# One key tile for both groups, a gather ring of twelve rows and the wait at the gather, in a hybrid decoder block

**Trace summary.** How to read it: one execution, slowest core, us unless ns; L and a number is a source line. 1 busy time by engine, 2 the same in 40 slices (tenths; PEclk the granted TensorE clock), 3 DMA queues, 4 the chain that set the end, 5 groups by cost and what they waited for, 6 DMA issues and landing times.

```text
span 3692.7 us, 39821 instructions
## 1 busy us (share of the span) xinstructions
PE 2463.4 (67%) x13292; PEld 1110.6 (30%) x13292; DVE 2453.6 (66%) x5312; ACT 762.5 (21%) x1916; POOL 2368.6 (64%) x2146
## 2 busy tenths in 40 slices
PE   7889936756575658655865677566866677655556
PEld 4665622312141214221431224121432134311111
DVE  2632655677667796779577876879587876744441
ACT  1211102212221212122221222121211222111111
POOL 1000146777777777777677766777587766777775
PEclk9999966887687877778776777887687866877788
DMA  7432288898989998999899988999799996999998
GB/s 269 155 130 75 79 318 331 308 368 324 347 297 368 354 383 320 345 362 376 291 335 345 346 329 287 352 341 354 263 331 348 354 336 237 351 362 408 382 408 334
DMA packets 328279, 1163.60 MB, mean 315 GB/s; under 512 B 38021, under 2 KB 46213, under 8 KB 326153
## 3 DMA queue, kind: packets, MB, share of 16 engines
q0 software_dynamic: 299008, 1088.06, 79.7%
q1 hardware_dynamic: 29066, 72.98, 5.5%
HBM read 1147.54 MB, written 13.37 MB: 314 GB/s over the span
## 4 chain that ended last, share of the span: by engine, by line
PE 31%; DMA 18%; DVE 17%; issue 17%; POOL 13%; ACT 4%; POOLq 0%; ACTq 0%; DVEq 0%
POOL ring L777 13%; DMA ring<-in_peer_v,idxv 11%; PE ps L1420 10%; DMA ring<-in_peer_u,idxu 6%; DVE ring L1687 6%; PE ps L1240 4%; PE ps L1355 3%; PE ps L1382 3%; PE ps L1341 3%; PE ps L1079 2%; DVE W L1885 2%; DVE mx L1882 2%; PE ps L1249 1%; PE ps L1394 1%; ACT W L999 1%
## 5 line engine op out<-in xcount | busy, mean ns | idle before, releaser
L1420 PE MATMUL ps<-ring,diags 64*64 64x512 f32 x8192 | 1375.5, 804 | 991.7 <-DMA ring<-in_peer_v,idxv 807.0
L1687 DVE CUSTOM_DVE_ANT_0 ring<-ring,HX 128x1024 f32<-128x1024 f32 x1024 | 1238.3, 1222 | 568.4 <-DMA ring<-in_peer_u,idxu 561.3
L777 POOL DMA_INDIRECT ring<-in_peer_u,idxu x1024 | 1166.7, 1139 | 482.1 <-issue 284.4
L777 POOL DMA_INDIRECT ring<-in_peer_v,idxv x1024 | 1163.1, 1136 | 380.5 <-issue 277.6
L1420 PEld LDWEIGHTS ps<-ring,diags 64*64 64x64 f32 x8192 | 369.1, 168 | 1917.1 <-issue 1525.4
L1059 ACT ACTIVATE diags<-ident,wgt 128x64 f32<-128x64 f32 x1024 | 283.3, 338 | 752.0 <-PE ps L1420 744.2
L1240 PE MATMUL ps<-W,ring 128*128 128x512 f32 (+4 forms) x640 | 211.5, 485 | 10.1 <-ACT ring L843 9.9
L1882 DVE MAX8 mx<-W 128x8 f32<-128x384 f32 (+5 forms) x192 | 171.2, 892 | 2.9
L1885 DVE MATCH_REPLACE8 W<-mx,W 128x384 f32<-128x384 f32 (+5 forms) x192 | 168.1, 875 | 0.0
L738 POOL DMA_DIRECT2D HX<-in_x x7 | 3.7, 532 | 249.1 <-DVE HX L1555 249.1
L1901 DVE CUSTOM_DVE_ANT_0 W<-ps,W 128x256 f32<-128x256 f32 (+6 forms) x56 | 46.1, 824 | 166.4 <-PE ps L1341 166.0
(11 more groups left out here) (380 smaller groups left out, 2210.0 us busy)
## 6 DMA issues: line engine op xcount, KB each, us to landing
ring<-in_w_ada SPq DMA_DIRECT2D x32, 512.0 KB, 4.3
ring<-in_peer_u,idxu POOLq DMA_INDIRECT x1024
ring<-in_peer_v,idxv POOLq DMA_INDIRECT x1024
spill<-ring SPq DMA_DIRECT2D x7, 1280.0 KB, 4.5
ring<-in_w_ada SPq DMA_DIRECT2D x8, 1024.0 KB, 5.4
W<-spill SPq DMA_DIRECT2D x14, 512.0 KB, 5.3
W<-in_w_in SPq DMA_DIRECT2D x3, 2048.0 KB, 14.6
HX<-in_x POOLq DMA_DIRECT2D x9, 512.0 KB, 4.6
```

What stands on the lines that cost most here:

```text
L777: pool.indirect_dma_start(out=buf, out_offset=None, in_=table[0], in_offset=bass.IndirectOffsetOnAxis(ap=index[:, n:n + 1], axis=0)).then_ ...
L1420: last = te.matmul(dst[outs, cols], diag[(n + m) % GR][half, :], bufs[m][half, cols], start=(n == 0), stop=(n == SLOTS - 2))
L1687: ve.tensor_tensor_reduce(buf, buf, h2c, 1.0, 0.0, ALU.mult, ALU.add, dots[:, n:n + 1]).then_inc(dot.sem, 1)
```

**Starting point.**

| | before |
|---|---|
| median of 3 runs (lowest, highest) | 3677.67 us (3676.65, 3693.65) |
| profiled execution: own time, span | 3694.42 us, 3692.7 us |
| busy: PE, VectorE, ScalarE, GpSimd | 2463.4, 2453.6, 762.5, 2368.6 us |
| granted TensorE clock, mean | 0.791 |
| gathers of u: busy, mean | 1166.7 us, 1139 ns |
| gathers of v: busy, mean | 1163.1 us, 1136 ns |
| u dot products on VectorE: busy, mean | 1238.3 us, 1222 ns |
| TensorE idle until a v tile landed | 807.0 us |
| VectorE idle until a u tile landed | 561.3 us |
| DMA read, mean rate | 1147.54 MB, 314 GB/s |

**Task.**

```python
q = apply_rope(q.reshape(b_, s_, 8, 64), cos, sin)      # 8 heads
k = apply_rope(k.reshape(b_, s_, 2, 64), cos, sin)      # 2 key groups, 4 heads each
attn_out = dsa_attention(q, k, v, q_idx, k_idx, w_idx)
x = x + g1 * rmsnorm(concat([attn_out, ssd_out]) @ w_out, post_mix_g)
...
u_sel = jnp.take(u, eidx, axis=0)                       # per block of 128 tokens
act = jax.nn.gelu(jnp.einsum('thkd,td->thk', u_sel, xb), approximate=False) * g
v_sel = jnp.take(v, eidx, axis=0)
f = jnp.einsum('thk,thkd->td', act, v_sel)
```

**Change tried.** The copies of key group 0 and 1, which stood twice each (so that every head found its keys at its own half of the partitions), become one tile `kT` with group 0 in partitions 0 to 63 and group 1 in 64 to 127; ScalarE orders the query heads so that heads 0 to 3 lie in the lower and 4 to 7 in the upper half. The 1024 columns that this frees go to a twelfth row of the ring, and the early rows of `u` use six ring rows (6 to 11) instead of four (7 to 10). In `room` the increment of a semaphore that nothing waits for, which stood between the wait and the gather, is gone. Offsets of tiles follow; of these and of the early block's tiles only a part is shown.

```diff
-RING = 11
+RING = 12
-FIRST_ROW, FEW_ROWS = 7, 4
+FIRST_ROW, FEW_ROWS = 6, 6
...
-        KV = sb("KV", 4 * SEQ)
-        k0T, k1T, kiT = (KV[:, i * SEQ:(i + 1) * SEQ] for i in range(3))
-        vv = grid(KV[:, 3 * SEQ:4 * SEQ], NB)
+        KV = sb("KV", 3 * SEQ)
+        kT, kiT = KV[:, 0:SEQ], KV[:, SEQ:2 * SEQ]
+        vv = grid(KV[:, 2 * SEQ:3 * SEQ], NB)
...
             def room(g):
                 ...
                     else:
                         vused.wait(pool, b, n // 2 + 1)
-                    pool.sem_inc(s_room, 1)
...
             def project(b, more, weave):          # ScalarE
...
-                sc.copy(raw[:, 0:512], bank(2))
+                sc.copy(raw[:, 0:512].rearrange("p (i a d) -> p a i d", a=2, d=HD),
+                        bank(2).rearrange("p (a i d) -> p a i d", a=2, d=HD))
...
-                kk = bank(3)[:, 0:128].rearrange("p (g d) -> p g d", g=2)
-                for twice in range(2):
-                    sc.copy(raw[:, 512:768].rearrange("p (g t d) -> p g t d", g=2, t=2)[:, :, twice, :], kk)
+                sc.copy(raw[:, 512:640], bank(3)[:, 0:128])
...
-                for i, kT in enumerate((k0T, k1T, kiT)):
-                    last = sc.copy(grid(kT, NB)[:, b, :], bank(4)[:, i * P:(i + 1) * P])
+                for i, keys in enumerate((kT, kiT)):
+                    last = sc.copy(grid(keys, NB)[:, b, :], bank(4)[:, i * P:(i + 1) * P])
...
             def project(b, more, weave):          # TensorE
...
-                turn(bank(4), rot[:, 512:896], 3).then_inc(a_rps.sem, 1)
+                turn(bank(4), rot[:, 512:768], 2).then_inc(a_rps.sem, 1)
...
             def scores(h):                        # TensorE, block b + 1
...
-                    half = slice(h % 2 * HD, h % 2 * HD + HD)
-                    kT = (k0T, k1T)[h // 4]
+                    half = slice(h // 4 * HD, h // 4 * HD + HD)
                     for part in wide_steps:
-                        last = te.matmul(SB[:, part], qT[half, h // 2, :], kT[half, part], start=True, stop=True)
+                        last = te.matmul(SB[:, part], qT[half, h % 4, :], kT[half, part], start=True, stop=True)
...
             def project(b, more, weave):          # VectorE
...
-                heads = 14 if few_keys(b) else 22
+                heads = 12 if few_keys(b) else 20
```

More of the change, by code:

```diff
@@ L337, in hybrid_block @@
         late_acc = [B2, h2c, B2, h2c]
-        keys_raw = grid(KV[:, 3072:4096], HEADS)
+        keys_raw = grid(KV[:, 2048:3072], HEADS)
         cosT, sinT = diags[:, 0:256], diags[:, 256:512]
@@ L344, in hybrid_block @@
         stag = ring[:, D:D + 2560]
-        raw = ring[:, 3584:4992]
-        rot = ring[:, 4992:6400]
+        raw = ring[:, 3584:4864]
+        rot = ring[:, 4864:6144]
         rtmp = mix[:, 0:704]
-        kv4 = grid(KV, 4)
-        eqT = grid(kv4[:, 0, 512:1024], 4)
-        ezs, eat, essd = (kv4[:, i, 512:1024] for i in (1, 2, 3))
+        kv3 = grid(KV, 3)
+        eqT = grid(kv3[:, 0, 512:1024], 4)
+        ezs = kv3[:, 1, 512:1024]
+        eat, essd = ring[:, 11264:11776], ring[:, 11776:12288]
         eSC, exdt, exw = P2, P2[:, 0:512], P2[:, 512:1024]
@@ L357, in hybrid_block @@
         extok, esmall = ring[:, 10496:11008], ring[:, 11008:11056]
-        emixT, eotmp = kv4[:, 0:2, 512:1024], kv4[:, 2:4, 512:1024]
+        emixT, eotmp = kv3[:, 0:2, 512:1024], grid(ring[:, 11264:12288], 2)
         wbuf = [ring[:, 8448 + i * D:8448 + (i + 1) * D] for i in range(2)]
@@ L910, in project @@
                 a_proj.wait(act, b, 2)
-                sc.copy(raw[:, 0:512], bank(2))
+                sc.copy(raw[:, 0:512].rearrange("p (i a d) -> p a i d", a=2, d=HD),
+                        bank(2).rearrange("p (a i d) -> p a i d", a=2, d=HD))
                 weave.upto(10 * b + 1)
                 a_proj.wait(act, b, 3)
-                kk = bank(3)[:, 0:128].rearrange("p (g d) -> p g d", g=2)
-                for twice in range(2):
-                    sc.copy(raw[:, 512:768].rearrange("p (g t d) -> p g t d", g=2, t=2)[:, :, twice, :], kk)
+                sc.copy(raw[:, 512:640], bank(3)[:, 0:128])
                 if not few_keys(b):
-                    sc.copy(raw[:, 896:1152], bank(3)[:, 256:512])
+                    sc.copy(raw[:, 768:1024], bank(3)[:, 256:512])
                 sc.copy(vv[:, b, :], bank(3)[:, 128:256])
@@ L922, in project @@
                 if not few_keys(b):
-                    sc.copy(raw[:, 1152:1408], bank(4)[:, 0:256])
+                    sc.copy(raw[:, 1024:1280], bank(4)[:, 0:256])
                 for twice in range(2):
-                    sc.copy(raw[:, 768 + 64 * twice:832 + 64 * twice], bank(4)[:, 256:320])
+                    sc.copy(raw[:, 640 + 64 * twice:704 + 64 * twice], bank(4)[:, 256:320])
                 sc.copy(grid(dtwi, NB)[:, b, :], bank(4)[:, 320:336]).then_inc(a_raw.sem, 1)
@@ L1125, in early @@
                 for h in range(HEADS):
-                    half = slice(h % 2 * HD, h % 2 * HD + HD)
-                    at = h % 2 * 4 + h // 2
-                    last = te.matmul(pair[:, at * P:(at + 1) * P], eqT[half, h // 2, :], (k0T, k1T)[h // 4][half, 0:P],
+                    half = slice(h // 4 * HD, h // 4 * HD + HD)
+                    last = te.matmul(pair[:, h * P:(h + 1) * P], eqT[half, h % 4, :], kT[half, 0:P],
                                      start=True, stop=True)
@@ L1154, in early @@
                 for h in range(HEADS):
-                    at = h % 2 * 4 + h // 2
-                    last = te.matmul(pair[:, at * HD:(at + 1) * HD], grid(ePT, HEADS)[:, at, :],
+                    last = te.matmul(pair[:, h * HD:(h + 1) * HD], grid(ePT, HEADS)[:, h, :],
                                      vv[:, 0, h // 4 * HD:(h // 4 + 1) * HD], start=True, stop=True)
@@ L1262, in project @@
                 if not few_keys(b):
-                    turn(bank(3), rot[:, 896:1408], 4)
-                turn(bank(4), rot[:, 512:896], 3).then_inc(a_rps.sem, 1)
+                    turn(bank(3), rot[:, 768:1280], 4)
+                turn(bank(4), rot[:, 512:768], 2).then_inc(a_rps.sem, 1)
             pe.wait_ge(s_mod, 1)
@@ L1740, in early @@
                 vec.wait_ge(e_av, 1)
[L1741 to L1745, removed]
+                ve.tensor_tensor(grid(eat, HEADS), grid(pair[:, 0:512], HEADS), over_last(rsums, HD), ALU.mult)\
+                    .then_inc(e_attn, 1)
                 add_late(2, 3, 4)
```

**After the run.** New time over old: 0.9909, so faster.

| | before | after |
|---|---|---|
| median (lowest, highest), 12 runs each | 3682.24 us (3673.59, 3695.91) | 3655.24 us (3631.95, 3666.64) |
| ratio, 95% interval | | 0.9909 (0.9884 to 0.9935) |
| profiled execution: own time, span | 3694.42, 3692.7 us | 3660.58, 3658.8 us |
| gathers, busy in all | 2329.8 us | 2332.7 us |
| TensorE idle until a v tile landed | 807.0 us | 778.0 us |

What follows compares the result with a forecast made beforehand. From 441 us on, GpSimd's cycle for 2048 gathers of 512 KB was taken to set the time. Savings of 20, 5, 12 and 4 us sum to 41 us, giving 3637 us; predicted 3640 us, range 3600 to 3685 us.

Steps and rivals of the forecast that it cites:

- The waits for room cost little more than the transfers do: Gathers on GpSimd, 1400 to 2200 us: 0.10 us of each 1.56 us is waiting for a free row, 1.16 us busy.
- A twelfth row absorbs 40 us, half of it given back, 20 us: TensorE's waits for room: one gather further ahead saves a quarter of 159 us; loaded transfers return half, leaving 20 us.
- Two more early rows give 5 us: VectorE's waits for room, mostly among early rows behind dots run back to back: two more rows save 5 us.
- The wait at the gather gives 12 us: Dropping the increment after releases saves 0.2 us in 209 waits, 42 us at most; 12 us counted.
- The key tile gives 4 us: Eight projected blocks each drop one transpose, one copy and two rotated heads, about 0.5 us each: 4 us.
- A wait held by the gather delays each issue, 3739 us: Strongest opposite case: 0.05 us more on each of 2048 gathers, 102 us, less the 41 us gain: 3739 us.
- The transfers are the real limit and the extra row only lengthens their queue, 3665 us: Likelier failure of the forecast: transfers bound the kernel and the twelfth row only lengthens their queue, giving 3665 us.

**Why the prediction was right on the time and wrong on where it comes from.**

The forecast was 3640 us with a range of 3600 to 3685 us, from a sum of 41 us. The measured gain is 27 us by medians (3682.24 to 3655.24 us) and 33 us by the ratio of 0.9909. The main cause is the space that the single key tile frees, used for two more early rows and a twelfth ring row. With both of these and the key tile, but with the increment still between wait and gather, the kernel stood at 0.9901 (0.9870 to 0.9933) of the time before; with the key tile alone at 0.9981 (0.9956 to 1.0007). The two together are thus worth about 30 us. How they share it is not settled. Taken out of the whole change one at a time (3649.7 us on that chip), four early rows gave 3664.6 us and eleven later rows 3664.7 us, 15 us each by medians (10 and 14 us by the ratios); added to the key tile alone, they gave 11 and 12 us by medians (2 and 8 by the ratios). The intervals of single ratios are 7 to 16 us to each side, and except for the two together they overlap.

- **The waits for room cost little more than the transfers do: not borne out.** In one loaded stretch, from 1400 to 2200 us, nothing moved (513 gathers at 339 GB/s after, 514 at 341 GB/s before). But over the whole traces before and after, GpSimd's waits for a free row beyond the ordinary 0.30 us fell by 32 us, its gathers grew by 3 us (2329.8 to 2332.7 us), and the span fell by 34 us. GpSimd's time is made of these waits, its gathers and the issue between them; had loaded transfers taken the waits back, its gathers would have grown by more.
- **A twelfth row absorbs 40 us, half of it given back, 20 us: right in kind, the parts too large.** From GpSimd's copy of the indices ahead of the first v gather, which comes after 52 gathers, to the end, five traces with twelve rows have 26 us less of these waits than five with eleven and 9 us longer gathers, and they take 19 us less, though the two sets also differ in the early rows and the release. By run times the row is worth 8 to 15 us.
- **Two more early rows give 5 us: this step failed.** The forecast put the waits behind dots that VectorE runs back to back. But VectorE itself stood waiting for rows to land: the first gather of the kernel before starts at 441.47 us, its dot at 445.63 us, and the next gather into that row at 447.68 us. That round of 6.2 us does not fit into four gathers of 1.25 us each, and no other round of the four rows in that kernel is shorter. In the chain of work that ended last, the landing of u rows held 60% of the stretch from 443 to 558 us with four rows and 43% of the stretch from 441 to 537 us with six. The copy ahead of the first v gather moved from 556.6 to 559.0 us in five kernels with four early rows to 534.8 to 540.4 us in five with six, 20 us on average. VectorE's order passed the delay on: with six rows its last RoPE starts at 485 instead of 497 us and the 8 MB of weight loads behind it at 500 instead of 515 us. Beside these loads a gather comes every 2.72 us, and the 17 that are left then take 36.5 instead of 42.8 us. Of the 20 us, 10 to 15 us reached the end in the whole kernel and 2 to 11 us with the key tile alone. The next such copy, that of the u indices of block 1, leads by 14.5 us on average over the same kernels. A part of what is lost between the two copies can be estimated: the weights land at 550 us with six rows and 565 us with four, 13 and 7 us behind the copy ahead of the first v gather, and 6 us more at half the gather rate is about 3 us. The rest was not traced.
- **The wait at the gather gives 12 us: the mechanism was right, the size was not.** The release fell from 0.81 to 0.27 us, 0.5 us and not the 0.2 us assumed. But with the increment put back the whole kernel lost 4 us by medians and 1 us by ratios; the faster release alone, on top of the key tile, gave 5 and 0 us. One reason is the count: of the 209 waits only 83 are longer than the 0.30 us that any gather has, at 0.54 us each 45 us at most. Another is seen beside the weight loads, where the gathers came every 2.7 us with either release. That this holds for most of the other releases is not shown.
- **The key tile gives 4 us: not contradicted.** Alone it took 3682.7 us against 3686.3 us, ratio 0.9981 with 1 inside its interval. The last RoPE's six operations fell from 0.89 to 0.82 us each.
- **A wait held by the gather delays each issue, 3739 us: did not come.** Gathers that find their row free show 0.30 us of issue before and after.
- **The transfers are the real limit and the extra row only lengthens their queue, 3665 us: not so, as far as shown.** The measured 3655 us lies between this and the forecast of 3640 us. The 9 us by which the gathers grow with twelve rows may be such a queue, but the five kernels with twelve rows still take 19 us less.

That the sum came near is in part luck: the term for the release was too large (12 us against 0 to 5 us) and the one for the early rows too small (5 us against 10 to 15 us), and the two errors nearly cancel. The term for the twelfth row (20 us against 8 to 19 us) was near.

The Trainium skill ("DMA: Bandwidth & Descriptors", Anatomy of one DMA — SWDGE (gpsimd) path) gives about 2.0 us of fixed cost and bytes over 436 GB/s for a transfer that GpSimd issues. Worked out for 512 KB that is an estimate of 3.2 us. The trace does not agree: the first gather's dot, which waits for it, starts 4.2 us after it, and where landings were recorded, from 600 to 3400 us in the whole kernel with four early rows, a gather landed after 4.3 us at least and 6.3 us in the median. The measured times decide.

**What to carry to other kernels.**

Look in the stage where a ring is shortest, not only in the longest: with six rows instead of four, GpSimd's waits for dots up to 558 us fell from 51 to 27 us there, and VectorE's last RoPE and the bulk load behind it started 12 and 15 us sooner. To judge a ring, pair each gather with its own consumer, and compare the round, from a gather to the next one into the same row, with the time in which the engine issues one gather for each row (6.2 against 5.0 us here). The dot that happens to start next after a gather is an older gather's. Do not count a wait that is no longer than the ordinary gap: 126 of 209 were not. And compare the waits of a trace with the time of that same execution: 45 us less of waits stood beside 34 us between two executions whose kernels differ by 12 us in the median.

**What the runs showed of the hardware.**

- A semaphore increment of its own between a wait and an indirect gather on GpSimd adds 0.54 us after a release (0.81 against 0.27 us), and nothing that the trace shows where no wait was due (0.30 us in both).
- With gathers and 4 MB loads from two queues the core held 407 to 410 GB/s over windows of 21 to 37 us, at a DMA share of 1.02 to 1.03, and the gathers got 193 GB/s of it, with four and with six ring rows in flight alike. The Trainium skill ("DMA: Bandwidth & Descriptors", Where 436 GB/s comes from) puts the ceiling of the sixteen ports at 435 GB/s; the plateau here lies about 6% under it.
- The kernel before spread by 0.6% over 12 runs and by 1.4% over 35, so a part that is worth 0.3% is seen in the trace's first mark (20 us apart, with a range of 2 us over five kernels with four rows and of 6 us over five with six) far more surely than in twelve times. At the later marks the traces spread more.
- From the start of an indirect gather of 512 KB to the start of the dot that waited for it, the shortest way in the early stage of the kernel before was 4.2 us, with GpSimd busy for 1.0 us of it.
